# Where the split weights of the 512-column products lie in SBUF: ring slots moved by 192 bytes

### What does this kernel compute?

```python
h  = rmsnorm_2(x,  g_attn) * (1 + sc1)  + sh1          # 256 tokens
hc = rmsnorm_2(xc, g_attn) * (1 + csc1) + csh1         # 256 context tokens
cq, ckv, kr, qn, kn, vn, f = split_columns(h @ w_in)
cq_c, ckv_c, kr_c, qn_c, kn_c, vn_c, f_c = split_columns(hc @ w_in)
kv = rmsnorm_2(ckv, g_kv) @ w_ukv                      # for both: k_nope and v of 8 heads
q  = rmsnorm_2(cq, g_q) @ w_uq
# latent attention over 512 keys, neighbourhood attention, Fourier mixer
x = x + gt1 * (concatenate([o_mla, o_na, o_fn]) @ w_out)
```

### What was edited?

The 18 chunks that are multiplied with 512 columns (joint from its fifth chunk, kr, uk) are split into two further views of the ring, `hi_w` and `lo_w`, which start 192 bytes above `hi` and `lo` and have the same slots of 4,096 bytes. Nothing else is moved: each engine has the same instructions in the same order, with another address for these chunks.

A slot of the raised view reaches 192 bytes into the next slot of the plain view. Where the next slot still holds a chunk of the plain view (v - 3), `split_hi` therefore waits for one more used chunk. `spills` is true for 398, 400, 444, 445 and 446. For 399, in the last slot, the 192 bytes fall behind the ring.

```diff
+WIDE = ((LY["joint"].base + LY["joint"].c, LY["xonly"].base), (LY["uk"].base, LY["uq"].base))
+assert all(end % RING == 0 for _, end in WIDE)
+
+
+def wide(v):
+    return isinstance(v, int) and any(first <= v < end for first, end in WIDE)
+
+
+def spills(v):
+    return wide(v) and not wide(v - RING + 1) and v % RING < RING - 1
...
         hi = at("hi", [P, RING, CW], F32R, o_hi)
         lo = at("lo", [P, RING, CW], F32R, o_lo)
+        hi_w = at("hi_w", [P, RING, CW], F32R, o_hi + 192)
+        lo_w = at("lo_w", [P, RING, CW], F32R, o_lo + 192)
...
-        def ring(shifted, plain, v, slot):
-
-            return (shifted if isinstance(v, int) and v < SHIFTED else plain)[:, slot, 0:CW]
+        def ring(shifted, plain, apart, v, slot):
+
+            return (shifted if isinstance(v, int) and v < SHIFTED else apart if wide(v) else plain)[:, slot, 0:CW]
...
                 act.wait_ge(raw_full[slot], 16 * (turn + 1))
-                act.wait_ge(chunk_used, v + 1)
-                act.activation(ring(hi_a, hi, v, slot), raw[:, slot, :], ACT.Copy).then_inc(hi_done, 1)
+                act.wait_ge(chunk_used, v + 2 if spills(v) else v + 1)
+                act.activation(ring(hi_a, hi, hi_w, v, slot), raw[:, slot, :], ACT.Copy).then_inc(hi_done, 1)
```

More of the change, by code:

```diff
@@ L1221, in weights @@
                 v = k + it * ly.cpi
-                return ring(hi_a, hi, v, v % RING), ring(lo_a, lo, v, v % RING)
+                return ring(hi_a, hi, hi_w, v, v % RING), ring(lo_a, lo, lo_w, v, v % RING)
             def piece(ly, it, hf, j, n, xs, x_ready=None, width=HW, first_bank=None, turn=None, col0=0, used=True,
@@ L1821, in split_lo @@
                 dve.wait_ge(hi_done, v + 1)
-                dve.tensor_tensor(ring(lo_a, lo, v, slot), raw[:, slot, :], ring(hi_a, hi, v, slot).bitcast(F32), ALU.subtract)\
+                dve.tensor_tensor(ring(lo_a, lo, lo_w, v, slot), raw[:, slot, :], ring(hi_a, hi, hi_w, v, slot).bitcast(F32), ALU.subtract)\
                    .then_inc(lo_done, 1)
             def split_beside(v, slot, c0, c1):
-                second = [x.rearrange("p (k c) -> p k c", c=P)[:, :, c0:c1] for x in (raw[:, slot, :], ring(hi_a, hi, v, slot))]
+                second = [x.rearrange("p (k c) -> p k c", c=P)[:, :, c0:c1] for x in (raw[:, slot, :], ring(hi_a, hi, hi_w, v, slot))]
                 dve.wait_ge(hi_done, v + 1)
```

### What does the profiler show before the change?

The page is one execution under the profiler, slowest core; times in us unless marked ns, Lnnn a source line. Parts: engine busy times, 40 slices in busy tenths (PEclk is TensorE's granted clock), DMA queues, the critical chain, the costliest instruction groups (busy, mean ns, idle before and its releaser), DMA issues.

```text
span 2316.3 us, 49549 instructions
## 1 busy us (share of the span) xinstructions
PE 2302.2 (99%) x19168; PEld 2252.3 (97%) x19168; DVE 1664.1 (72%) x2506; ACT 1124.5 (49%) x1503; POOL 0.2 (0%) x4
## 2 busy tenths in 40 slices
PE   9999999999999999999999999999999999999998
PEld 9999999999999999999989988799999999999998
DVE  6687778788778888788887655557666566655665
ACT  6455545544445553445523342455554355534554
POOL 0000000000000000000000000000000000000000
PEclk9999999999999999999999999999999999999999
DMA  7876667588778877887568622064565555555554
GB/s 283 295 277 222 221 250 256 186 308 300 269 253 292 300 279 244 275 287 254 200 227 281 237 70 96 24 208 162 193 197 194 193 192 193 191 198 191 191 195 141
DMA packets 143756, 511.02 MB, mean 221 GB/s; under 512 B 15886, under 2 KB 19228, under 8 KB 143260
## 3 DMA queue, kind: packets, MB, share of 16 engines
q1 hardware_dynamic: 141776, 507.60, 64.0%
q10 hardware_dynamic: 1868, 1.85, 0.2%
HBM read 507.28 MB, written 2.11 MB: 220 GB/s over the span
## 4 chain that ended last, share of the span: by engine, by line
PE 95%; DVE 2%; ACT 1%; DMA 1%; issue 0%; SPq 0%; ACTq 0%; DVEq 0%
PE ps L1245 29%; PE ps L1246 29%; PE ps L1247 29%; PE ps L1272 1%; PE ps L1273 1%; PE ps L1274 1%; PE ps L1620 1%; DVE lo_a L1822 1%; DMA raw<-in_stream 1%; PE ps L1733 1%; DVE wm L1852 1%; PE ps L1363 0%; PE ps L1430 0%; PE ps L1611 0%; PE ps L1727 0%
## 5 line engine op out<-in xcount | busy, mean ns | idle before, releaser
L623 ACT ACTIVATE hi<-raw 128x1024 fp32r<-128x1024 f32 x654 | 693.0, 1061 | 806.2 <-PE ps L1247 721.0
L1822 DVE TENSOR_TENSOR lo<-raw,hi 128x1024 fp32r<-128x1024 f32 x652 | 795.0, 1222 | 385.0 <-ACT hi L623 381.2
L1245 PE MATMUL ps<-hs,hi 128*128 128x256 f32 (+1 forms) x3040 | 851.8, 280 | 0.4 <-DVE hs L2663 0.3
L1247 PE MATMUL ps<-hs,lo 128*128 128x256 f32 (+1 forms) x3040 | 851.1, 280 | 0.0
L1246 PE MATMUL ps<-hs,hi 128*128 128x256 f32 (+1 forms) x3040 | 851.1, 280 | 0.0
L1245 PEld LDWEIGHTS ps<-hs,hi 128*128 128x128 f32 x3040 | 570.9, 188 | 5.5 <-DVE hs L2663 0.8
L1246 PEld LDWEIGHTS ps<-hs,hi 128*128 128x128 f32 x3040 | 571.0, 188 | 4.5
L1247 PEld LDWEIGHTS ps<-hs,lo 128*128 128x128 f32 x3040 | 570.7, 188 | 4.4
L1245 PE MATMUL ps<-hid,hi 128*128 128x256 f32 x1408 | 388.6, 276 | 0.0
L1247 PE MATMUL ps<-hid,lo 128*128 128x256 f32 x1408 | 388.6, 276 | 0.0
L1246 PE MATMUL ps<-hid,hi 128*128 128x256 f32 x1408 | 388.6, 276 | 0.0
(11 more groups left out here) (358 smaller groups left out, 2720.3 us busy)
## 6 DMA issues: line engine op xcount, KB each, us to landing
raw<-in_stream SPq DMA_DIRECT2D x753, 512.0 KB, 4.2
wm<-in_mod_stream SPq DMA_DIRECT2D x192, 512.0 KB, 4.9
out_tokens<-y_final SPq DMA_DIRECT2D x4, 512.0 KB, 3.7
h<-in_tokens SPq DMA_DIRECT2D x3, 544.0 KB, 8.8
z<-gn_lines ACTq DMA_DIRECT2D x2, 768.0 KB, 11.0
cx<-in_ctx_tokens SPq DMA_DIRECT2D x6, 256.0 KB, 5.9
cbx<-in_c_rows SPq DMA_DIRECT2D x1, 1024.0 KB, 7.7
cbc<-in_c_rows SPq DMA_DIRECT2D x1, 1024.0 KB, 6.7
```

Of the source, the lines that this page charges most:

```text
L623: act.activation(ring(hi_a, hi, v, slot), raw[:, slot, :], ACT.Copy).then_inc(hi_done, 1)
L1245: pe.matmul(acc_, w_hi[:, w], x_hi, start=kt == 0, stop=False)
L1247: ins = pe.matmul(acc_, w_lo[:, w], x_hi, start=False, stop=kt == last_k)
L1822: dve.tensor_tensor(ring(lo_a, lo, v, slot), raw[:, slot, :], ring(hi_a, hi, v, slot).bitcast(F32), ALU.subtract)\
```

### How long did it take before?

| | |
|---|---|
| Median of three runs | 2318.57 us |
| The profiled execution | 2318.09 us |
| its span, first to last instruction | 2316.3 us |
| TensorE busy | 99% of the span |
| TensorE's share of the chain that ended last | 95% |
| mean granted TensorE clock | 0.999 of full speed |
| 512-column fp32r matmuls | 416: 288 in joint, 32 in kr, 96 in uk |

### What happened to the run time?

The edit hardly moved the run time (+0.18%).

The changed kernel takes 2323.11 us (median of 17 runs, 2320.38 to 2325.79), the kernel before, run beside it, 2318.40 us (17 runs, 2315.03 to 2321.63). The ratio is 1.0018, 95% interval 1.0011 to 1.0024: slower by 2.5 to 5.6 us. The profiled execution's span grew from 2316.3 to 2320.5 us, by 4.2 us.

What follows compares the result with a forecast made beforehand. TensorE, holding 95% of the chain that ended last, was taken to bound the kernel. From the profiled 2318.09 us, plus 3.8 (stall), plus 0.7 (clock), minus 2.8 (address) gave 2319.8 us; range 2315.0 to 2325.1.

Steps and rivals of the forecast that it cites:

- The distance with 512 columns: Joint, kr and uk: start-to-start distance of 416 products falls from 233.3 to 226.7 ns, minus 2.8 us.
- kv1's order: In layer kv1, 272 columns, weights-minus-activations distance 64 modulo 256 was best; 0 cost 1.9 ns more per product.
- the two 256-column pieces: Two 256-column products in xonly doing one 512-column product's work: 226.7 ns, taken as the forecast distance.
- (a): Rival for the 512-column products: distance falls to a bare pass, minus 7.6 us, 2315.0 us; chance 0.15.
- a bare pass: One pass of a plain 512-column product without fp32r, 215 ns; the low end for the new distance.
- (c): Rival for the 512-column products: kv1's order carries over, 0 worse than 64, plus 3.6 ns, 2324.1 us; chance 0.24.
- (b): Rival for the 512-column products: the address has no effect, leaving 2322.6 us; chance 0.14.
- The waits: Five splits wait for one more used chunk; only 446 costs, delaying head 0's `mix2` behind vn's copies, plus 3.8 us.
- (d): Rival at head 0's `mix2`: no stall, copies of vn get past the late split, 2315.3 us; chance 0.06.
- (e): Rival after head 0's `mix2`: the stall passes to the next heads and grows, over 2325 us; chance 0.03.
- The low clock: Behind TensorE's wait at `mix2`: granted clock may fall, bounds 0 and 1.4 us, half taken, plus 0.7 us.
- The slower case: Whole kernel slower than 2323.2 us, mainly through a longer 512-column distance; chance 0.27.

### Why was the prediction right, and where it was not?

**The distance with 512 columns.** The term was minus 6.7 ns, 226.7 ns, 65.3 us for joint; measured 65.28. In uk it came to 4 to 5 ns, so the term was minus 2.6 and not 2.8 us. The number was right and its reason was not, so that it came out is in part luck: I set kv1's order aside because a row of 512 columns is a whole number of 256 bytes and one of 272 isn't. One of 256 columns is too, and there distance 0 is worse than 64, as in kv1. And the two 256-column pieces whose time I took stood at 64; at 0 they take 240.0 ns. What decides between 256 and 512 columns is not known from these runs (joint and kr read their 512 columns as two rows of 256, uk as one row of 512, and both gain); that two 256-column pieces at 64 take as long as one of 512 at 0 may be chance.

The rivals: (a) falls, since the distance stayed 11.7 ns above a bare pass. (c) had kv1's evidence on its side and fell all the same. (b) falls by joint's 65.28 us, and by the 97 us of the run with all chunks 192 bytes higher. The Trainium skill ("SBUF — State Buffer", section "Who interferes with whom") gives TensorE two read ports that are independent of each other; these 97 us don't agree with it. That TensorE's reads of the two sides meet is the nearest reading, since kv1 goes with the distance and vn slows down with the roles changed; where they meet is not shown.

**The waits.** 398, 400, 444 and 445 cost nothing, as said. 446 was to start `mix2` 3.8 us late; 3.78 were measured, by the chain of rows that was written down, and the run with the waits alone shows the same. Rivals (d) and (e) fall.

**The low clock.** This is the term that was mis-sized: 0.7 us, with bounds of 0 and 1.4, against 1.8. `mix2` took 1.07 us longer to the first keys product. Then the first chunk of keys, from its first product's start to its last's, before and after, and the second chunk after:

```profile
1360.60:1366.16 5.56, 5.56 (x25) 4.49 (x24) 2.20 (x7) 1.79 (x5) 0.00 (x0) 1.00 0.20 77
1365.12:1371.26 6.14, 6.14 (x25) 5.00 (x24) 1.76 (x6) 1.55 (x5) 0.00 (x0) 0.88 0.17 65
1375.62:1381.07 5.45, 5.45 (x25) 4.48 (x24) 3.52 (x10) 1.79 (x5) 0.00 (x0) 1.00 0.29 99
```

The first chunk took 0.6 us longer, where its own distance should have taken 0.1 off; the second shows that distance at full clock, 237.0 ns, where it was 241.4 before. Two errors are in the term. The upper end was too low: I took 18 products in 3.40 us from the earlier trace rows, but that count holds the ones that the stretch cuts at its edges; at the 213 ns from start to start that the trace has there it is 16, and 1.6 us. And half of the price was taken because one of two waits had been followed by a low clock. Those waits were shorter than this one, 1.9 and 1.8 us against 3.6, so the whole price was the nearer row. But the length of a wait does not decide alone: with all chunks 192 bytes higher TensorE waited 2.9 us where it had waited 1.9, and behind it the granted clock stayed at 1.00:

```profile
334.00:337.40 3.40, 3.40 (x31) 3.40 (x31) 2.75 (x6) 1.10 (x3) 0.00 (x0) 1.00 0.35 112
```

**What was not foreseen.** xonly's first part at its second level, 0.4 us, with the reserve made above on its cause.

**The sum again**, with what was measured: 2318.4 + 3.8 + 1.8 - 2.1 (joint and kr) - 0.5 (uk) + 0.4 = 2321.8 us; the interval of the ratio goes from 2321.0 to 2324.0. The forecast of 2319.8 was 3.3 us short of the 2323.1 measured, 1.1 by the clock, 0.4 by xonly, 0.2 by uk, 0.3 because it started from the profiled execution and not from the median; the rest lies within the interval. In the two profiles that I compared, 1.0 us more comes from waits early in block 1 that the change doesn't touch (3.7 and 1.0 us after, 1.9 and 1.8 before; in the experiments the first is 2.6 to 3.5), and 0.7 goes again at the start of block 2's feed-forward part, some 150 products that were at the second level before and mostly not after (nor in the run with the waits alone, whose addresses are the old ones). The slower case was given 0.27, and the point from which it decides, 2323.2, was missed by 0.1; but the mechanism that I gave it, a longer distance, isn't the one that made the kernel slower.

### What carries over to other kernels?

Before weights or activations are moved to another address, measure the distance of matmul starts at that address in each shape that uses it: the same 192 bytes gave joint's 512 columns 6.7 ns and, in the run with all chunks raised, cost 256 columns as much. Compare more than one trace before a few ns are put down to the address: the same instructions at the same addresses ran at 113.3 ns in one and at 117.8 in another. Where a new address needs a longer wait, look in every engine's program for what is queued behind the waiting instruction; here 2.6 us of gain were lost to four copies that stood behind one late split, and the part of the change that needs no such wait is faster than both kernels. A wait of TensorE is dearer than its length if the clock falls behind it.

### What did the runs show of the hardware?

The start-to-start distance of fp32r products, each with a weight load of its own, depends on the stationary minus the moving side's address modulo 256 bytes: with 512 columns in joint and kr 226.7 ns at 0, 229.0 at 192, 232.3 to 234.2 at the six others that were tried; with 256 columns and the ring as the stationary side 113.3 at 64 and 117.8 to 120.0 at 0, 32, 128 and 192. In vn, with the sides changed round, it is 120.0 at 0 too, but 113.3 at 192. At 64 a 256-column stretch can also settle at 117.8 ns, for a cause that these runs leave open. After TensorE stood still for 3.6 us the granted clock fell to 0.50 (1.2 GHz) in both runs with that wait, and it didn't where products that nothing reads filled most of that time; after shorter waits it fell in some traces (1.9 us) and not in others (2.9 us).
